# Output projection of the last pair of differential attention heads: two tiles at a time, all inside the loop over units

### What is the reference?

```python
def diff_attn_core(q, k, v, lam):
    s = jnp.einsum('bqhcd,bkhcd->bhcqk', q, k) * DIFF_HEAD_DIM ** -0.5
    p = jax.nn.softmax(s, axis=-1)
    w = p[:, :, 0] - lam * p[:, :, 1]
    return jnp.einsum('bhqk,bkhe->bqhe', w, v)

def finish(o):
    o = rms_norm(o, subln_gain) * (1.0 - lam_init)
    return o.reshape(b, l, D_MODEL) @ w_out
...
    x = x + g1 * o_lat
    x = x + g2 * swiglu(modulate(rms_norm(x, norm_gain[i, 1]), sh2, sc2), ffn_w_in[i], ffn_w_out[i])
```

### Which lines change?

The projection parts of pairs 0 to 2 are issued in twos, so all 24 now lie inside the units 24 to 31, with one place left empty in unit 28 and both in unit 31. Before, 15 lay there and 9 behind them, between the last unit's steps. The generators that feed TensorE and VectorE run on empty afterwards. The splits of weight block `do` 2 move from units 29 to 31 to units 26 to 28, those of block 3 from behind the units to units 29 to 31, and the split of the first feed-forward block moves ahead of the last head's normalisation on ScalarE and VectorE.

```diff
--- before.py
+++ after.py
@@ -103,7 +103,6 @@
 
 DIFF = [(w, f) for f in range(4) for w in ("dk", "dq", "dv")] + [("do", f) for f in range(4)]
 NARROW = DIFF + FOX
-TAIL_PARTS = [(0, 1), (2, 3), (4,), (5, 6), (7, 8)]
 QK = ("k0", "kc", "k1", "q0", "q1")
 
 
@@ -1050,7 +1049,12 @@
                         n = 16 + 4 * f + m // 2
                         pe.wait_ge((dA_free, dB_free)[m % 2], n)
                         out_part(f, m, bank[6 + m % 2], (dA_done, dB_done)[m % 2])
+                        if m % 2:
+                            yield
+                    if f == 1:
                         yield
+                while True:
+                    yield
 
             def stat(name, f):
 
@@ -1143,20 +1147,10 @@
                     turn(u - 1, 1)
                 if u + 1 < 4 * HEADS:
                     scores(u + 1)
-            for n in TAIL_PARTS[0]:
-                next(beside)
             turn(4 * HEADS - 1, 0)
-            for n in TAIL_PARTS[1]:
-                next(beside)
             turn(4 * HEADS - 1, 1)
-            for n in TAIL_PARTS[2]:
-                next(beside)
             head_product(HEADS - 1)
-            for n in TAIL_PARTS[3]:
-                next(beside)
             head_stat(HEADS - 1)
-            for n in TAIL_PARTS[4]:
-                next(beside)
 
             pe.wait_ge(a_exp, 8 * HEADS)
             pe.wait_ge(dC_free, C_OF[("hs", 7)] + 1)
@@ -1911,19 +1905,20 @@
                         head_hi(2)
                         head_hi(3)
                     split_parts(("do", 1), (2 * x, 2 * x + 1))
-                elif x == 4:
-                    head_hi(4)
-                    head_hi(5)
-                elif x >= 5:
-                    split_parts(("do", 2), ((0,), (1, 2), (3,))[x - 5])
+                elif x < 5:
+                    if x == 4:
+                        head_hi(4)
+                        head_hi(5)
+                    split_parts(("do", 2), ((0,), (1, 2), (3,))[x - 2])
+                else:
+                    split_parts(("do", 3), ((0,), (1, 2), (3,))[x - 5])
             head_root(HEADS - 2)
             keep_turned(4 * HEADS - 1)
             head_hi(6)
-            split_parts(("do", 3), range(4))
             head_raw(HEADS - 1)
+            split_hi(S_OF[("in", 1, 0)])
             head_root(HEADS - 1)
             head_hi(7)
-            split_hi(S_OF[("in", 1, 0)])
             squares(3, False, range(6))
             norm(3, False)
             modulated_hi(3)
@@ -2594,11 +2589,16 @@
 
                 yield
                 for f in range(3):
-                    for m in range(8):
+                    for m in (0, 2, 4, 6):
                         if f and m == 0:
                             dve.wait_ge(dB_free, 16 + 4 * f)
                         add_out(f, m)
+                        add_out(f, m + 1)
                         yield
+                    if f == 1:
+                        yield
+                while True:
+                    yield
 
             out_adds = adds()
             split_parts(("dv", 0), range(4))
@@ -2631,30 +2631,20 @@
                         head_lo(5)
                     if x < 2:
                         split_parts(("do", 1), (2 * x, 2 * x + 1))
-                    elif x >= 5:
-                        split_parts(("do", 2), ((0,), (1, 2), (3,))[x - 5])
+                    elif x < 5:
+                        split_parts(("do", 2), ((0,), (1, 2), (3,))[x - 2])
+                    else:
+                        split_parts(("do", 3), ((0,), (1, 2), (3,))[x - 5])
                 if u:
                     keep_turned(u - 1)
                 if f == 3:
                     next(out_adds)
-            for n in TAIL_PARTS[0]:
-                next(out_adds)
             head_out(HEADS - 2)
-            for n in TAIL_PARTS[1]:
-                next(out_adds)
             keep_turned(4 * HEADS - 1)
             head_lo(6)
-            split_parts(("do", 3), (0, 1))
-            for n in TAIL_PARTS[2]:
-                next(out_adds)
-            split_parts(("do", 3), (2, 3))
-            for n in TAIL_PARTS[3]:
-                next(out_adds)
+            split_lo(S_OF[("in", 1, 0)])
             head_out(HEADS - 1)
             head_lo(7)
-            for n in TAIL_PARTS[4]:
-                next(out_adds)
-            split_lo(S_OF[("in", 1, 0)])
             for m in range(8):
                 if m == 0:
                     dve.wait_ge(dB_free, 28)
```

### Where does the old version spend its time?

How to read it: one execution, slowest core, us unless ns; L and a number is a source line. 1 busy time by engine, 2 the same in 40 slices (tenths; PEclk the granted TensorE clock), 3 DMA queues, 4 the chain that set the end, 5 groups by cost and what they waited for, 6 DMA issues and landing times.

```text
span 2551.0 us, 34466 instructions
## 1 busy us (share of the span) xinstructions
PE 2417.1 (95%) x14270; PEld 2017.0 (79%) x14270; DVE 1283.8 (50%) x2067; ACT 872.2 (34%) x1455; POOL 387.1 (15%) x311
## 2 busy tenths in 40 slices
PE   7899999999988999998999998999999999999997
PEld 3588888888877777756888886988988878877777
DVE  1485534453546767785333335366665444444333
ACT  2242111211114444544222124354545334345321
POOL 0230000000012545501000000244334300000000
PEclk9899999999999999999999999999999999999999
DMA  9833332331431111112333322222221121111222
GB/s 319 255 83 100 99 116 82 100 116 50 128 120 50 50 34 34 50 33 69 97 99 99 99 87 80 66 67 67 67 67 67 51 83 51 51 50 61 89 83 91
DMA packets 252063, 220.71 MB, mean 87 GB/s; under 512 B 7352, under 2 KB 243283, under 8 KB 251524
## 3 DMA queue, kind: packets, MB, share of 16 engines
q1 hardware_dynamic: 248392, 217.86, 27.5%
q10 hardware_dynamic: 3260, 0.58, 0.1%
q0 software_dynamic: 256, 0.07, 0.0%
HBM read 214.23 MB, written 6.26 MB: 86 GB/s over the span
## 4 chain that ended last, share of the span: by engine, by line
PE 57%; DVE 4%; ACT 4%; issue 2%; POOL 1%; DVEq 0%; ACTq 0%; POOLq 0%
PE two L650 10%; PE bank L1256 4%; PE bank L1444 4%; PE bank L650 4%; PE bank L1252 3%; PE bank L1236 3%; PE two L1198 3%; PE bank L1425 2%; PE bank L980 2%; PE two L1083 2%; PE bank L1109 2%; PE two L1464 2%; PE two L1213 1%; PE bank L950 1%; PE bank L962 1%
## 5 line engine op out<-in xcount | busy, mean ns | idle before, releaser
L2389 DVE TENSOR_TENSOR wL<-ring,wH 128x512 fp32r<-128x512 f32 x224 | 181.5, 825 | 228.2 <-ACT wH L1705 228.0
L2378 DVE TENSOR_TENSOR wL<-ring,wH 128x2048 fp32r<-128x2048 f32 (+1 forms) x80 | 179.0, 2237 | 217.4 <-ACT wH L1696 217.2
L1696 ACT ACTIVATE wH<-ring 128x2048 fp32r<-128x2048 f32 (+1 forms) x80 | 149.5, 1868 | 354.1 <-DMA ring<-in_ffn_w_out 74.6
L650 PE MATMUL two<-h1H,wH 128*128 128x512 f32 x496 | 198.4, 400 | 0.0
L650 PE MATMUL two<-h1L,wH 128*128 128x512 f32 x496 | 196.5, 396 | 0.0
L650 PE MATMUL two<-h1H,wL 128*128 128x512 f32 x496 | 196.2, 396 | 0.0
L1705 ACT ACTIVATE wH<-ring 128x512 fp32r<-128x512 f32 x224 | 133.6, 623 | 60.8 <-PE bank L1236 21.1
L3004 POOL TENSOR_TENSOR rstd<-rstd,sq 128x768 f32<-128x768 f32 (+1 forms) x15 | 30.9, 2057 | 617.9 <-ACT sq L1732 616.7
L2294 DVE SCALAR_TENSOR_TENSOR adacc<-ring,cond,adacc 128x256 f32<-128x256 f32 x308 | 123.8, 479 | 0.0
L1256 PE MATMUL bank<-unH,wH 128*128 128x272 f32 (+1 forms) x384 | 116.0, 302 | 0.0
L1767 ACT ACTIVATE gateS<-two 128x512 f32<-128x512 f32 x44 | 26.3, 598 | 262.1 <-PE bank L655 112.5
(11 more groups left out here) (602 smaller groups left out, 6907.0 us busy)
## 6 DMA issues: line engine op xcount, KB each, us to landing
ring<-in_ffn_w_in SPq DMA_DIRECT2D x88, 512.0 KB
ring<-in_w_in SPq DMA_DIRECT2D x40, 1024.0 KB
ring<-in_w_ada SPq DMA_DIRECT2D x32, 1024.0 KB
early<-in_w_ada SPq DMA_DIRECT2D x16, 1024.0 KB, 11.5
ring<-in_ffn_w_out SPq DMA_DIRECT2D x16, 1024.0 KB
ring<-in_diff_w_in SPq DMA_DIRECT2D x12, 1024.0 KB
ring<-in_w_proj_ssd SPq DMA_DIRECT2D x8, 1024.0 KB
ring<-in_ffn_w_out SPq DMA_DIRECT2D x8, 768.0 KB
```

Of the source, the lines that this page charges most:

```text
L650: m = nc.tensor.matmul(bank[3 * s + half], w, r[:, 0:LAT], start=i == 0, stop=i == n - 1)
L1696: nc.scalar.activation(hi, raw, ACT.Copy).then_inc(w_hi, 1)
L2378: nc.vector.tensor_tensor(lo, raw, hi.bitcast(F32), ALU.subtract).then_inc(w_lo, 1)
L2389: nc.vector.tensor_tensor(lo, raw, hi.bitcast(F32), ALU.subtract).then_inc(q_lo, 1)
```

### How fast was the old version?

| | |
|---|---|
| median of 3 runs | 2554.53 us (2552.77 to 2562.66) |
| time of the profiled execution | 2552.77 us |
| its span in the profile | 2551.0 us |
| TensorE matmul busy | 2417.1 us (95%) |
| VectorE busy | 1283.8 us (50%) |
| ScalarE busy | 872.2 us (34%) |
| GpSimd busy | 387.1 us (15%) |
| mean granted TensorE clock | 0.979 |

### What happened to the run time?

The edit cost 0.62% of the run time.

The changed kernel took 2573.26 us (median of 9 runs, 2563.22 to 2575.7) beside 2555.44 us (9 runs) of the kernel before. The ratio is 1.0062, 95% interval 1.0049 to 1.0076: about 16 us slower (the medians differ by 17.8 us), above the forecast range. The profiled execution took 2575.16 us.

The account below looks back on a forecast made before the run. TensorE was taken to bound most of units 24 to 31, the softmax chain through VectorE the last, then the last head's latency. 11.5 - 8.7 + 1 gave about +4 us: 2558 us, between 2549 and 2567.

Parts of the forecast that it names:

- The parts cost 1.39 us of TensorE each, 15.2 us for eleven.: Ahead of the last unit's scores: 24 parts instead of 13, each 1.39 us of TensorE, 15.2 us for 11 more.
- The parts fill about 3.4 us of TensorE's pauses, so the units grow by 11.5 us.: Units 24 to 31: pauses of 2.12 and 2.01 us take about 3.4 us; last maxima come about 11.5 us later.
- this wait: In the units: two banks with pairs make TensorE wait for both residual additions, 0.66 us each, ahead of the next maxima.
- Behind the last unit 8.7 us come back, less 1 us for clock.: Last maxima to final projection: 8 us back, 0.7 more in its first part; net clock loss over the kernel 1 us.
- My sum of 19 us: Last maxima to final projection without the nine parts: about 19 us of latency, where 27.2 us passed before.
- The strongest way to the slower side: Clock losses at each new pause plus bank waits in every unit: near 2568 us, slower by over 0.5%, chance 0.08.

Follow-up runs that it names:

- the second: The unaltered changed kernel run again beside the kernel before, on another variant's chip: 2570.81 us beside 2558.76, ratio 1.0048 (1.0030 to 1.0067).

### Why was the prediction wrong?

The forecast was 2558 us, about 4 us slower, within 0.5%; the kernel took 2573.26 us, 0.62% slower. The direction of the sum was right, its size was not, and the range up to 2567 us was too narrow.

The main cause of the loss: the eleven projection parts moved into the units ahead of the last scores cost these units 13.69 us, and the emptied stretch behind the last unit gives only 1.80 us back, because TensorE runs there at a lower clock and the last head's steps still follow one another. In two traces of the changed kernel the stretch from the scores of unit 24 to the feed-forward took 117.37 and 117.41 us instead of 105.48.

- **The parts cost 1.39 us of TensorE each, 15.2 us for eleven.** This is about right as a price of the matmuls: up to the last scores, where all eleven more are counted, TensorE was busy 13.2 us more (50.57 to 63.75 us). The missing 2.0 us fit a gain in clock, 0.94 to 0.98: two sets of scores that had run at the lower clock, 2.83 and 2.91 us, now take 1.5 us.
- **The parts fill about 3.4 us of TensorE's pauses, so the units grow by 11.5 us.** (15.2 less 3.4 is 11.8.) This step failed. TensorE's waits for ScalarE's copy did shrink, from 5.4 to 1.3 us, but its idle time in the units rose from 5.93 to 7.55 us. Waits for the two banks took their place, 3.71, 0.43 and 0.84 us in three units: a bank filled by one part of a pair is free only when VectorE has added it, and the additions stand at the end of a queue that is itself busy 60 of 73.6 us. I had named this wait and given it no time of its own. Moving the place that is left empty to where the longest of these waits stood did not help: the pause of 3.71 us became one of 3.13 us on another output of the same queue, and the units were 0.6 us longer. No run shows one engine alone setting the pace: with 12.0 us of VectorE's additions taken away the units became 4.9 us shorter, with 14.3 us of TensorE's matmuls taken away 5.9 us, and with eight whole parts left out of two units, 11.1 us of TensorE, only 2.85 us. Pairs against single parts, and more than two banks, were not tried.
- **Behind the last unit 8.7 us come back, less 1 us for clock.** This is the term that was mis-sized most: 1.80 us came back. The kernel before with nine parts simply left out there took 2.0 us less in that stretch, with its units unchanged. The parts had been covering latency, which I had said, and had also been keeping TensorE at its full clock, which I had put at 1 us. Emptied, the stretch showed a granted clock of 0.76 and 0.81 instead of 1.00; the last head's product took 8.11 us where the same product took 5.31 us in unit 29. Filling the pauses with useless matmuls brought 3.7 us back. The Trainium skill, "TensorE: Matmul & The Clock Gate", section "HAM oscillation", says that a TensorE that waits long enough between bursts of work is throttled again and starts each burst cold. The trace agrees for this product, 8.11 against 5.31 us, but the matmuls behind the 3.71 us pause in the units began fast. From the rows I estimate the low clock at 4.9 us: 3.0 in the product (8.11 us against 5.15 in the chain of the kernel before) and 1.9 in the first 21 matmuls of the final projection (6.93 us against 21/24 of 5.74). My sum of 19 us from the last maxima to the final projection was made of durations of a stretch at full clock, with that 1 us beside it; the first matmul that needs the last head started after 24.25 us, and after 22.42 us with the pauses filled. What remains of the missing 6.9 us (8.7 less 1.80), some 2 us, I put down to latency that the sum had left out; no run shows it by itself. Ten parts, not nine, left this stretch, since one of unit 31 also lay behind the last maxima.
- **The splits moved into the units do not matter much.** The forecast gave them no price. With those of the last weight block and of the first feed-forward block put back behind the last unit, the stretch was 2.9 us shorter, 0.4 of it in the units.
- **The strongest way to the slower side**, clock losses at each new pause with waits for the banks in every unit, was named with 2568 us and given a chance of 0.08. Part of it came true: the waits for the banks came in three units, and the clock was lost behind the last unit, while within the units it rose. It deserved far more.

What stays open: the stretch explains 11.9 us; the medians differ by 17.8 us in the first comparison, by the ratio's interval 12.5 to 19.4 us, and by 12.1 us in the second. Outside the stretch the program took 2445.5 us in the trace before, 2455.7 and 2454.5 us in those of the changed kernel, and 2442.8 to 2453.8 us in the variants whose whole stretch was read. Of the 10.2 and 9.0 us that the changed kernel is longer there, 5.4 and 3.7 lie ahead of the scores of unit 24, where the code is the same, and the rest behind the first feed-forward product. No part of the change acts in either place, and whether a few of these microseconds belong to it the runs do not tell.

### What carries over to other kernels?

Work that one engine does between the steps of a latency chain may cost next to nothing there and nearly its full price elsewhere: before moving it, leave it out once and see how much the stretch shortens (here 12.5 us of matmuls were worth 2.0). Pauses of an engine that is 90% busy, beside another that is 84% busy, may not be free to fill: here the waits for one engine's copies gave way to waits for the other's additions. A stretch emptied of matmuls paid a second time here, in the clock of the matmuls that remained.

### What did the runs show of the hardware?

The rows show the granted clock at two levels, 2.4 GHz (1.00) and 1.2 GHz (0.50), and which one follows a pause is not told by the pause's length alone. In the kernel before, the scores that came shortly after 2.12 us of waiting ran slowly (2.83 us, 0.52 granted), while after 2.59 us of waiting the final projection ran at full speed (0.23 us between matmuls). In the changed kernel a pause of 3.71 us left the next three matmuls fast (0.98 granted), and the slow ones (0.43 us apart, 0.50 granted) began 0.8 us later. The Trainium skill, "TensorE: Matmul & The Clock Gate", section "Part 1: The HAM clock gate", says that the same kernel shows varying numbers of cold matmuls from run to run. The two traces of the changed kernel do not show it, as the slow matmuls behind this pause began 0.8 us into the burst in both.

VectorE's multiplication of one softmax map took 1.71 us in unit 24 and 0.61 us in later units, on the same shape. These are VectorE's rows of both, and GpSimd's that overlaps the slow one:

```profile
1087.01 1.71 DVE L2524 TENSOR_SCALAR P<-P,attmx 128x768 f32<-128x768 f32 x1
1098.47 0.61 DVE L2524 TENSOR_SCALAR P<-P,attmx 128x768 f32<-128x768 f32 x1
```

```profile
1085.68 1.28 POOL L3030 TENSOR_TENSOR adacc<-adacc,kt 128x512 f32<-128x512 f32 x1
1087.04 1.27 POOL L3032 TENSOR_TENSOR qT<-qT,adacc 128x512 f32<-128x512 f32 x1
```

Whether GpSimd's work causes the slowness was not tried. The slow instruction lengthens VectorE's queue by 1.1 us in the very unit behind which the 3.71 us pause stands; the kernel before has it too (1.67 us in unit 24).
